# The gate product of a hybrid encoder block: taken ahead of the last expert block, whose own output is multiplied with the gate matrix by itself

**Profiler page.** One profiled execution on the slowest core, in us unless ns is written; L12 is line 12 of the kernel. 1 busy time (PEld: TensorE's weight loads), 2 busy tenths in 40 slices (PEclk: granted clock), 3 DMA queues, 4 the chain that ended last, 5 costly groups with the idle time before them and its releaser, 6 DMA issues.

```text
span 1161.9 us, 19324 instructions
## 1 busy us (share of the span) xinstructions
PE 951.5 (82%) x6682; PEld 423.9 (36%) x6683; DVE 248.9 (21%) x573; ACT 257.6 (22%) x393; POOL 30.7 (3%) x18
## 2 busy tenths in 40 slices
PE   6999999998987688899876666686666668999686
PEld 5667644333333233343332222232222223433232
DVE  2432765112121111111121111110110111111124
ACT  3113313112123111221221111111111111222114
POOL 0060102000000000000000000000000000000000
PEclk9999999899999899999998788898888879999998
DMA  9952235199999999999999999999999999999950
GB/s 328 378 222 76 95 145 217 39 387 432 429 389 429 428 429 428 429 427 373 428 428 430 428 428 430 427 430 426 430 427 429 428 429 428 429 427 430 426 223 37
DMA packets 40603, 420.65 MB, mean 362 GB/s; under 512 B 4935, under 2 KB 6248, under 8 KB 16776
## 3 DMA queue, kind: packets, MB, share of 16 engines
q1 hardware_dynamic: 40584, 420.38, 86.7%
HBM read 419.31 MB, written 1.05 MB: 362 GB/s over the span
## 4 chain that ended last, share of the span: by engine, by line
DMA 47%; PE 46%; issue 3%; DVE 2%; ACT 1%; SPq 0%; DVEq 0%; ACTq 0%
DMA ring<-in_w_up 46%; PE bank L965 9%; PE bank L981 6%; PE bank L1001 5%; PE bank L649 5%; PE bank L947 3%; PE bank L992 2%; PE bank L1118 2%; PE bank L818 2%; PE bank L937 2%; PE bank L643 1%; DMA ring<-in_w_down 1%; PE bank L698 1%; PE bank L790 1%; PE bank L844 1%
## 5 line engine op out<-in xcount | busy, mean ns | idle before, releaser
L981 PE MATMUL bank<-ring,work 128*32 128x512 f32 x1600 | 226.2, 721 | 113.1 <-DMA ring<-in_w_up 111.6
L965 PE MATMUL bank<-ring,work 128*64 128x512 f32 x704 | 159.1, 604 | 12.0 <-DMA ring<-in_w_up 5.6
L981 PEld LDWEIGHTS bank<-ring,work 128*32 128x32 f32 x1600 | 64.8, 129 | 258.2 <-issue 257.5
L1465 DVE TENSOR_SCALAR work<-bank 64x512 f32<-64x512 f32 x25 | 17.1, 683 | 455.0 <-PE bank L981 455.0
L947 PE MATMUL bank<-work 64*128 64x512 f32 x288 | 73.0, 624 | 26.5 <-issue 26.5
L992 PE MATMUL bank<-ring,work 128*32 128x512 f32 x800 | 91.0, 595 | 3.4 <-issue 2.9
L965 PEld LDWEIGHTS bank<-ring,work 128*64 128x64 f32 x704 | 50.5, 139 | 113.0 <-issue 92.4
L582 ACT ACTIVATE work<-work 64x512 f32<-64x512 f32 x25 | 15.8, 631 | 332.9 <-DVE work L1466 332.9
L1001 PE MATMUL bank<-ring,work 128*64 128x512 f32 x352 | 78.0, 595 | 7.2 <-issue 6.3
L937 PE MATMUL bank<-small,work 128*128 128x64 bf16 x1776 | 72.4, 199 | 1.4 <-DVE small L1358 1.4
L649 PE MATMUL bank<-ring 128*128 128x256 f32 x320 | 71.5, 382 | 1.0 <-DVE ring L1164 1.0
(11 more groups left out here) (268 smaller groups left out, 708.1 us busy)
## 6 DMA issues: line engine op xcount, KB each, us to landing
ring<-in_w_gate SPq DMA_DIRECT2D x62, 2048.0 KB, 28.8
ring<-in_w_up SPq DMA_DIRECT2D x62, 2048.0 KB, 29.2
ring<-in_w_down SPq DMA_DIRECT2D x62, 2048.0 KB, 29.2
ring<-in_w_in SPq DMA_DIRECT2D x6, 2048.0 KB, 15.0
ring<-in_w_out SPq DMA_DIRECT2D x1, 4096.0 KB, 17.2
ring<-in_w_ple_gate SPq DMA_DIRECT2D x2, 2048.0 KB, 30.7
h<-in_x SPq DMA_DIRECT2D x2, 512.0 KB, 4.3
ring<-in_dft SPq DMA_DIRECT2D x4, 256.0 KB, 10.4
```

The lines of the kernel that those rows point to most:

```text
L965: m = pe.matmul(ps[bk][64 * hh:64 * hh + 64, :], xg[:, SLOTS * k:SLOTS * k + SLOTS], w[:, j, 512 * hh:512 * hh + 512], start=False, stop=k ...
L981: m = pe.matmul(ps[4][NARROW * q:NARROW * q + NARROW, :], xg[:, SLOTS * k:SLOTS * k + NARROW], (wg, wu)[q // 2][:, j, 512 * (q % 2):512 * ...
```

**Old kernel.**

| quantity | before |
|---|---|
| three runs, us | 1168.89, 1163.88, 1168.72 |
| profiled execution, us | 1163.8 |
| its span, us | 1161.9 |
| TensorE matmul busy, us | 951.5 (82%) |
| VectorE / ScalarE busy, us | 248.9 / 257.6 |
| mean granted TensorE clock, share of full | 0.94 |
| DMA read, MB, and mean rate | 419.31, 362 GB/s |
| gate products (L1118) in the chain of waits, last 132 us, x64 | 7.12 + 20.62 us |
| busy shares 1110-1120 us: TensorE, DMA | 6.32 of 10 us, 0.85 |
| busy shares 1130-1140 us: TensorE, DMA | 10.00 of 10 us, 0.00 |

**Task.**

```python
h = h + mix
h = h + moe_ffn(rms_norm(h, g_ffn[i]), router_w[i], router_b[i], w_gate[i], b_gate[i],
                w_up[i], b_up[i], w_down[i], b_down[i])
e = rms_norm(p[i] @ w_ple[i], g_ple[i])
gate = jax.nn.sigmoid(h @ w_ple_gate[i] + b_ple_gate[i])
h = h + gate * e
...
return rms_norm(h, g_final)
```

```python
g = jnp.minimum(xb @ w_gate[e] + b_gate[e], SWIGLU_LIMIT)
u = jnp.clip(xb @ w_up[e] + b_up[e], -SWIGLU_LIMIT, SWIGLU_LIMIT)
a = (u + 1.0) * (g * jax.nn.sigmoid(SWIGLU_ALPHA * g))
return a @ w_down[e] + b_down[e]
```

**Change tried.** The last expert (number 31) is always given at least one block, as experts 0 and 1 were, and is taken out of the loop over experts; its slots of the ring are shifted by two turns. The two loads of w_ple_gate go into the queue ahead of its six chunks. The loop over blocks stops one block earlier. Then the sums without the last block are added to h, h is transposed, and the four gate products (gate_part) are done in between the steps of the last block, each kept with the bias added in the space of wple (keep_part). The last block's output y (at most 64 rows) is turned, multiplied with w_ple_gate (gate_of_y), and the result is scattered onto the tokens and added (ps[4 + n]) ahead of the sigmoid. The scatter of y itself goes into fresh banks. A wide form of the last block exists beside the narrow one shown here.

```diff
--- before.py
+++ after.py
-        def tail_places(turn):
-            wpg = [wslot[slot_of(turn, c)] for c in (1, 2)]
-            return wpg
+        def gate_places(turn):
+            return [wslot[slot_of((turn + 1) % 3, c)] for c in (0, 1)]
...
-            turn_ = sp.value_load(table[0:1, TS + NE:TS + NX], min_val=0, max_val=2)
-            earlier = sp.value_load(table[0:1, TF + NE:TF + NX], min_val=0, max_val=CHUNKS * NB)
+            last = NE - 1
+            before = sp.value_load(table[0:1, TE + last - 1:TE + last], min_val=0, max_val=CHUNKS * NB)
+            landed = sp.value_load(table[0:1, TL + last:TL + NE], min_val=32, max_val=16 * NX)
+            turn_ = sp.value_load(table[0:1, TS + last:TS + NE], min_val=0, max_val=2)
+            earlier = sp.value_load(table[0:1, TF + last:TF + NE], min_val=0, max_val=CHUNKS * NB)
             for t in range(3):
                 with sp.If(turn_ == t):
-                    wpg = tail_places(t)
+                    wpg = gate_places(t)
                     for n in range(2):
-                        sp.wait_ge(s["used"], earlier + (5 + n))
+                        sp.wait_ge(s["used"], earlier + (4 + n))
                         sp.dma_start(wpg[n], a["w_ple_gate"][0, 512 * n:512 * n + 512].rearrange("(j p) n -> p j n", p=P)
                                      ).then_inc(d_wpg, 16)
+                    for c, (w, half_) in enumerate(CH):
+                        sp.wait_ge(s["used"], before + (c + 1))
+                        sp.wait_ge(d_w[c], landed)
+                        sp.dma_start(wslot[slot_of(t, c)], expert_rows(a[w], last, half_)).then_inc(d_w[c], 16)
...
+            with sc.If(narrow >= 1):
+                sc.wait_ge(s["g"], last + 1)
+                sc.activation(sg[0:SLOTS], g[0:SLOTS], ACT.Sigmoid, scale=ALPHA).then_inc(s["sg"], 1)
+                sc.wait_ge(s["sT"], last + 1)
+                sc.copy(selT, ps[4][:, 0:S]).then_inc(s["sTs"], 1)
+                sc.wait_ge(s["aTt"], last + 1)
+                sc.copy(actT[:, 0:S], ps[5][:, 0:S]).then_inc(s["aTe"], 1)
+            sc.wait_ge(s["used"], last * CHUNKS + CHUNKS)
+            sc.copy(y, ps[7][:]).then_inc(s["ye"], CHUNKS)
+            sc.wait_ge(s["yz"], 1)
+            sc.copy(zs, ps[5][:]).then_inc(s["yzs"], 1)
...
-            def scatter(done=None):
-
-                for i in range(TI):
+            def scatter(done=None, src=y, bank=0, fresh=False, tiles=range(TI)):
+                for i in tiles:
                     for hh in range(2):
                         r = slice(64 * hh, 64 * hh + 64)
-                        m = pe.matmul(ps[2 * i + hh][:], selT[r, P * i:P * i + P], y[r, :],
-                                      start=False, stop=False, skip_group_check=True)
+                        m = pe.matmul(ps[bank + 2 * i + hh][:], selT[r, P * i:P * i + P], src[r, :],
+                                      start=fresh, stop=fresh, skip_group_check=True)
...
-            turn_ = pe.value_load(table[0:1, TS + NE:TS + NX], min_val=0, max_val=2)
-            pe.wait_ge(s["ye"], blocks + CHUNKS)
+            last = pe.value_load(table[0:1, TX:TX + 1], min_val=0, max_val=NB)
+            loaded = pe.value_load(table[0:1, bass.ds(last + TB, 1)], min_val=0, max_val=16 * NX)
+            turn_ = pe.value_load(table[0:1, bass.ds(last + TR, 1)], min_val=0, max_val=2)
+            narrow = pe.value_load(table[0:1, bass.ds(last + TN, 1)], min_val=0, max_val=1)
+            pe.wait_ge(s["ye"], blocks)
             scatter(s["scat"])
             turn_h2(0)
+            turn_h2(1)
             pe.wait_ge(d_wpg, 32)
             pe.wait_ge(s["h2Ts"], 1)
             pe.wait_ge(s["h2Tv"], 1)
 
-            def final_gate(n, wpg):
+            def gate_part(n, wpg, ks=range(KD)):
 
                 i, hh = n // 2, n % 2
-                for k in range(KD):
+                for k in ks:
                     m = pe.matmul(ps[n][:], hT[:, k, P * i:P * i + P], wpg[k // 4][:, k % 4, 512 * hh:512 * hh + 512],
                                   start=k == 0, stop=k == KD - 1)
-                m.then_inc(s["gate"], 1)
-
-            for t in range(3):
-                with pe.If(turn_ == t):
-                    wpg = tail_places(t)
-                    final_gate(0, wpg)
-                    turn_h2(1)
-                    final_gate(1, wpg)
-                    pe.wait_ge(s["h2Ts"], 2)
-                    pe.wait_ge(s["h2Tv"], 2)
-                    final_gate(2, wpg)
-                    final_gate(3, wpg)
+                if ks[-1] == KD - 1:
+                    m.then_inc(s["part"], 1)
+            def turn_sel():
+                pe.wait_ge(s["a"], last + 1)
+                for i in range(TI):
+                    m = pe.transpose(ps[4][:, P * i:P * i + P], selw[:, i], ident)
+                m.then_inc(s["sT"], 1)
+            def turn_y():
+                pe.wait_ge(s["ye"], last * CHUNKS + CHUNKS)
+                for j in range(4):
+                    m = pe.transpose(ps[6][:, P * j:P * j + P], y[:, P * j:P * j + P], ident)
+                m.then_inc(s["yT"], 1)
...
+            def last_sums(i):
+                pe.wait_ge(s["part"], 4)
+                pe.wait_ge(s["gp"], 2 * i + 2)
+                scatter(s["scat"], fresh=True, tiles=(i,))
...
+            def gate_of_y_narrow(wpg):
+                pe.wait_ge(s["yTs"], 1)
+                for hh in range(2):
+                    for j in range(4):
+                        at = SLOTS * j + NARROW * hh
+                        for n in range(2):
+                            q = 2 * n + j % 2
+                            m = pe.matmul(ps[5][NARROW * q:NARROW * q + NARROW, :], yT[:, at:at + NARROW],
+                                          wpg[hh][:, j, 512 * n:512 * n + 512], start=hh == 0 and j < 2,
+                                          stop=hh == 1 and j >= 2)
+                m.then_inc(s["yz"], 1)
+            def second_tile():
+                pe.wait_ge(s["h2Ts"], 2)
+                pe.wait_ge(s["h2Tv"], 2)
+            with pe.If(narrow >= 1):
+                for t in (2, 1, 0):
+                    with pe.If(turn_ == t):
+                        wpg = gate_places(t)
+                        gate_part(0, wpg)
+                        second_tile()
+                        open_biases_narrow()
+                        for c in (0, 2):
+                            pe.wait_ge(d_w[c], loaded + 16)
+                            pe.wait_ge(d_w[c + 1], loaded + 16)
+                            gate_up_narrow(c, wslot[slot_of(t, c)], wslot[slot_of(t, c + 1)])
+                            gate_part(1 + c // 2, wpg)
+                        turn_sel()
+                        for j in range(4):
+                            m = pe.transpose(ps[5][:, SLOTS * j:SLOTS * j + SLOTS], act[0:SLOTS, j:512:4],
+                                             ident[0:SLOTS, 0:SLOTS])
+                        m.then_inc(s["aTt"], 1)
+                        gate_part(3, wpg, range(4))
+                        pe.wait_ge(s["sTs"], last + 1)
+                        pe.wait_ge(s["aTe"], last + 1)
+                        for c in range(4, CHUNKS):
+                            pe.wait_ge(d_w[c], loaded + 16)
+                            down_narrow(c, wslot[slot_of(t, c)])
+                        gate_part(3, wpg, range(4, KD))
+                        turn_y()
+                        last_sums(0)
+                        gate_of_y_narrow(wpg)
...
+            last_sums(1)
+            pe.wait_ge(s["yzs"], 1)
+            scatter(s["gate"], src=zs, bank=4, fresh=True)
...
+            def keep_part(n):
+                i, cs = n // 2, slice(512 * (n % 2), 512 * (n % 2) + 512)
+                dve.wait_ge(s["part"], n + 1)
+                dve.tensor_tensor(final[:, i, cs], ps[n][:], bple[:, cs], ALU.add).then_inc(s["gp"], 1)
+            keep_part(0)
+            keep_part(1)
...
+            with dve.If(narrow >= 1):
+                dve.wait_ge(s["yT"], 1)
+                both = ps[6][:].rearrange("p (k r s) -> p k r s", k=KD, r=2)
+                once = yT[:, 0:S].rearrange("p (k s) -> p k s", k=KD)
+                dve.tensor_copy(once, both[:, :, 0]).then_inc(s["yT0"], 1)
+                dve.wait_ge(s["yT0"], 1)
+                dve.tensor_tensor(once, both[:, :, 1], once, ALU.add).then_inc(s["yTs"], 1)
+            for n in range(4):
+                dve.wait_ge(s["scat"], n // 2 + 3)
+                hp = h[:, n // 2, 512 * (n % 2):512 * (n % 2) + 512]
+                dve.tensor_tensor(hp, ps[n][:], hp, ALU.add).then_inc(s["h2"], 1)
 
             for n in range(4):
                 i, hh = n // 2, n % 2
                 cs = slice(512 * hh, 512 * hh + 512)
-                dve.wait_ge(s["gate"], n + 1)
-                dve.wait_ge(d_tail, 32)
-                dve.tensor_tensor(final[:, i, cs], ps[n][:], bple[:, cs], ALU.add).then_inc(s["gm"], 1)
+                dve.wait_ge(s["gate"], i + 1)
```

(142 more changed lines are left out.)

8 lines of the change are left out of this document (4 added, 4 removed).

**Outcome.** Slower: a run takes 1.2% more time than it did.

The change makes the kernel slower. Four runs took 1180.76 to 1181.55 us, median 1181.05; four of the kernel before 1163.88 to 1168.89 us, median 1167.12. The ratio is 1.0124, with a 95% interval of 1.0104 to 1.0145.

What follows compares the result with a forecast made beforehand. It took the kernel's end as bound first by the weight stream, then by TensorE: gate values at 1145 us, then 12.7 and 9.3 us of elementwise work, end at 1167 us; it forecast 1173 us, between 1163 and 1183 us.

Steps and rivals of the forecast that it cites:

- the likeliest case: Whole kernel: time within 0.5% of the kernel before, chance 0.45; faster by over 0.5% 0.17, slower by over 0.5% 0.38.
- The serial work: Kernel's end: three of four half tiles, hidden before, stand one after another, some 12.7 us, then the same 9.3 us.
- The weights end near 1118 us: Weight stream: the gate matrix's two loads, issued from 1085.23 us, need 30.7 us; the change moves no bytes.
- the sum had 46 us: TensorE without gap: gate products 28.1 us, last block's products 11.0, openings and transposes 1.7, turning y 1.6, its product 3.7.
- The first gate product starts at 1096.7 us: After w_down of the block before the last, 1086.88 us: same scatter, adds and transposes, 9.3 us as before.
- Copy and scatter: Behind y's product with the gate matrix: 2.3 us, giving gate values at 1145 us, 7 us before the old last product's end.
- The clock might slow the first gate product: Strongest way to a clearly slower time: thinner stretch ahead of that product, up to 7 us more, 1181 us.
- the summed 1167 us: Kernel's end after gate values at 1145 us and the elementwise work: 5 us later than 1161.9 us.

**Why the prediction was wrong.**

The prediction said 1173 us, no change over 0.5% in the likeliest case; measured were 1181.05 us, 1.2% slower. To compare traces, time is counted here from one point that all kernels share, the end of the w_down product of the block before the last: 75.0 us to the end in the kernel before, 92.1 us in the kernel after, 17.1 us more.

The main cause is two pauses in TensorE's instruction stream, one longer than before ahead of the moved work and a new one behind it, 11.9 us of the 17.1 with what they slowed: the time from the common point falls from 92.1 to 80.2 us when the shared last scatters are put inside each form of the last block and the register loads ahead of the loop. The other 5.2 us are what the moved products cost by themselves. In that kernel the gate values come 7.0 us earlier than the old last product's, but all at once, so that 12.2 us of elementwise work, which had hidden behind the products, stand behind them (21.5 us from the first gate value to the end, against 9.3 us). When, in the changed kernel, the first of the two row tiles leaves out the last block's share of its gate, so that its work can run beside TensorE's, the end comes 9.8 us earlier. The serial work the prediction had; the pauses it missed.

- The weights end near 1118 us and no bytes are added. Right: the DMA share is 0.95 from 1110 to 1120 us and 0.01 in the next 10 us.
- The four gate products (two row tiles by two column halves) don't all fit ahead of the stream's end, since TensorE has no gap once they begin. Right: from the first gate product to the end of y's product it took 45.8 us (1099.94 to 1145.75), where the sum had 46 us. Inside it the sum put the four products at 28.1 us, although its rows give 27.7 (7.12 + 20.62); they took 28.5 us, the last block's three weight products 10.6 us instead of 11.0. The last of the gate product's parts began at 1136.50 us, 18 us after the weights' end.
- The first gate product starts at 1096.7 us, as long after the preceding w_down product as in the kernel before. Wrong by 3.2 us: it started at 1099.94 us. The sum itself was half a microsecond off, as 1086.88 us and the same 9.33 us make 1096.2. Between the copy of the block's output and its scatter TensorE stood 6.13 us where the kernel before has 2.61. It loads four registers there instead of one, three of them from addresses that the first gives. With the four loads made ahead of the loop, beside the last scatters inside each form, the pause was 3.17 us.
- Copy and scatter behind the product of the last block's output y with the gate matrix take 2.3 us, so the gate values come at 1145 us, 7 us before the old last product's end. This is the step that failed: that term was 11.8 us (1145.75 to 1157.54), and the values came 4.9 us behind the old product's end. The copy took 0.58 us, but the scatter stands behind five unexecuted forms of the last block's code, and TensorE stood 7.96 us before it went on, then worked at a granted clock of 0.54. With the same scatters placed inside the executed form the term was 2.3 us, as summed: the pause disappeared, twelve scatter records took 2.85 us instead of 5.49, and the time from the common point fell from 92.1 to 82.7 us. With the executed form placed last, the pause moved ahead of the first gate product and became 19.61 us.
- The elementwise work then takes 22.0 us (12.7 and 9.3). Right: 21.5 us.
- The clock might slow the first gate product by up to 7 us, which was to give 1181 us. It didn't: the product took 7.12 us, at a granted clock of 1.00 from 1100 to 1110 us. The lower clock appeared behind the two pauses: 0.66 from 1090 to 1100 us and 0.54 from 1153.7 to 1160 us. That the measured 1181.05 us meet this number is luck, as they came about another way; besides, 7 us on the summed 1167 us make a span of 1174 us.

The account closes. Predicted were 80.1 us from the common point (1167 - 1086.9), measured 92.1. The jump and what it slowed are 9.4 us (92.1 - 82.7), the register loads 2.5 us (82.7 - 80.2). With the later pause gone and the earlier one back to 3.17 us the kernel needs 80.2 us, still 5.2 us more than the kernel before, as the sum of the prediction had it: 7 us won by earlier gate values, 12 us lost at the tail. The medians say the same less sharply: a ratio to the kernel before of 1.0124 for the change, and of 1.0054 (1.0037 to 1.0071) over ten runs with both pauses dealt with, which makes some 8 us instead of 11.9. The traces carry the split by cause, the medians its direction.

That the pause behind y's product belongs to the code jumped over is shown: it went away in two runs that changed only where code stands, and fell to 2.85 us in one that left three of the five forms out. That the time goes into fetching code is argued, from the packets of the instruction queue: in four kernels with different pauses TensorE went on 1.5 to 1.9 us after the last of them ended. Whether the price follows the amount of code or the number of jumps, which fell from three to two with it, is open. The Trainium skill, Runtime: NRT & Kernel Launch, section "Instruction fetch mechanics", says that an engine takes in its code ahead in sequence by blocks of 16 KiB, and that a taken branch out of the part held must fetch its target by DMA before it goes on. The traces agree with the block size and with a fetch at the jump: the 7.96 us hold two packets of the instruction queue, 0.03 MB together, and the 19.61 us ahead of the first gate product, with the executed form last, hold four of that queue and one of another.

**What to carry to other kernels.**

Moving a product from the end into a stretch that seems idle is worth what its last result gains, minus the elementwise work that had been hidden behind it; split the result so that one tile's tail can still run beside the next tile's product. Code that is written once for each of several cases and followed by shared code makes the engine jump over the cases that it didn't take, and here a case placed last cost more than one placed first (19.61 us ahead of it against 7.96 us behind); on a critical path put the shared code inside each case, and load the registers that it needs before the loop, while the engine waits anyway. When runs differ by a few microseconds of jitter in an earlier stage, measure from a common point in the trace.

**What the runs showed of the hardware.**

- A pause of TensorE that the profile only calls "issue" was set by code that is not executed: 2.85 us with two forms jumped over in two jumps, 7.96 us with five in three jumps, none to be seen with none in between. With the jumps ahead of the executed form, during the weight stream, it was 12.19 and 19.61 us.
- Such a pause cost twice, since the granted clock was low behind it: twelve scatter records took 5.49 us after 7.96 us of standing still (granted clock 0.54), against 2.85 us without it (1.00), and sixteen gate product records 9.82 us after 19.61 us, against 7.06 us for the same sixteen without the pause.
- The pauses ended 1.5 to 1.9 us after the end of a 16 KB packet of the instruction queue, in four kernels whose pauses were 2.85, 7.96, 12.19 and 19.61 us long.
- Four register loads by TensorE behind the loop, three of them from an address that the first gives, made a pause of 6.13 us out of one of 3.17 us.
